# Two table transfers moved three places back in the load queue of a hybrid encoder layer

## The edit

The two table loads are issued after `fetch(7)` instead of ahead of `fetch(5)`. No transfer is added or dropped, and no other engine's program changes.

```diff
+TABLES_AFTER = 7
...
                 for c in chunks:
                     fetch(c)
-            sp.dma_start(con[:], consts).then_inc(const_in, 16)
-            sp.dma_start(par[:, P_G2:], params[:, P_G2:]).then_inc(params_in, 16)
             for c in range(5, CHUNKS):
                 fetch(c)
+                if c == TABLES_AFTER:
+                    sp.dma_start(con[:], consts).then_inc(const_in, 16)
+                    sp.dma_start(par[:, P_G2:], params[:, P_G2:]).then_inc(params_in, 16)
                 if c == RESIDUAL_AFTER:
```

## What the kernel has to compute

```python
h = rmsnorm(x, norm1_g)
u = h @ w_in                                   # 2048 x 5120: value, gate, q, k, v
a = silu(layernorm(dwconv31(val * sigmoid(gate))))
b = softmax-weighted sum of three dilated windows over q, k, v (8 heads of 128)
x = x + concat([a, b]) @ w_out                 # 2048 x 2048
h2 = rmsnorm(x, norm2_g)
x = x + (silu(g) * v) @ w_down                 # [g|v] = dwconv3(h2 @ w_up), 2048 x 11264, 5632 x 2048
```

## The kernel as it stood

| | us |
|---|---|
| median of 3 runs | 708.13 |
| lowest and highest of them | 705.58, 708.16 |
| profiled execution, its own time | 707.1 |
| span of its slowest core (core 4) | 705.3 |
| span of its fastest core (core 1) | 697.8 |

### Its profile

One profiled execution on the slowest core, in us unless ns is written; L12 is line 12 of the kernel. 1 busy time (PEld: TensorE's weight loads), 2 busy tenths in 40 slices (PEclk: granted clock), 3 DMA queues, 4 the chain that ended last, 5 costly groups with the idle time before them and its releaser, 6 DMA issues.

```text
span 705.3 us, 8475 instructions; the slowest of 8 cores (697.8 to 705.3 us)
## 1 busy us (share of the span) xinstructions
PE 673.3 (95%) x3010; PEld 453.4 (64%) x3010; DVE 586.1 (83%) x848; ACT 554.2 (79%) x878; POOL 0.2 (0%) x4
## 2 busy tenths in 40 slices
PE   9999999999999999999989999999999889889886
PEld 5877777777778887655656666666665445445543
DVE  4578789898977645789989999999998888888985
ACT  4665968888767645679989999999997878788883
POOL 0000000000000000000000000000000000000000
PEclk9999999999999999999999999999999999999999
DMA  8996765755643899999999999999999999999992
GB/s 217 335 324 227 239 203 179 225 193 184 226 133 119 307 291 301 322 343 331 342 348 341 325 344 344 343 335 330 346 336 348 339 335 336 347 339 333 344 331 77
DMA packets 29815, 203.91 MB, mean 289 GB/s; under 512 B 3467, under 2 KB 3467, under 8 KB 6155
## 3 DMA queue, kind: packets, MB, share of 16 engines
q1 hardware_dynamic: 29773, 203.37, 86.3%
HBM read 202.83 MB, written 0.52 MB: 288 GB/s over the span
## 4 chain that ended last, share of the span: by engine, by line
PE 42%; DMA 29%; DVE 17%; ACT 8%; issue 3%; SPq 1%; ACTq 0%; DVEq 0%
DMA w_raw<-w_up_dram 19%; DVE w_low L820 14%; PE acc L1127 8%; PE acc L1129 8%; PE acc L1128 8%; DMA w_raw<-w_in_dram 5%; DMA w_raw<-w_down_dram 5%; ACT w_high L527 5%; PE side L1127 4%; PE side L1128 4%; PE side L1129 4%; PE acc L1371 2%; ACT up_conv L527 1%; DVE up_conv L966 1%; ACT up_middle_tap L527 1%
## 5 line engine op out<-in xcount | busy, mean ns | idle before, releaser
L820 DVE TENSOR_TENSOR w_low<-w_raw,w_high 128x1024 fp32r<-128x1024 f32 x373 | 439.1, 1220 | 85.3 <-ACT w_high L527 83.2
L527 ACT ACTIVATE w_high<-w_raw 128x1024 fp32r<-128x1024 f32 (+1 forms) x377 | 383.0, 1055 | 86.9 <-PE acc L1129 32.1
L1127 PE MATMUL side<-w_high,h_high 128*66 128x512 f32 (+1 forms) x448 | 179.0, 400 | 10.6 <-DVE w_low L820 10.3
L1128 PE MATMUL side<-w_low,h_high 128*66 128x512 f32 (+1 forms) x448 | 176.6, 394 | 0.0
L1129 PE MATMUL side<-w_high,h_low 128*66 128x512 f32 (+1 forms) x448 | 176.2, 393 | 0.0
L1127 PEld LDWEIGHTS side<-w_high,h_high 128*66 128x66 f32 (+1 forms) x448 | 62.9, 140 | 60.9 <-DVE w_low L820 25.8
L1127 PE MATMUL acc<-w_high,h_high 128*128 128x512 f32 x240 | 94.4, 393 | 0.1
L1129 PE MATMUL acc<-w_high,h_low 128*128 128x512 f32 x240 | 93.6, 390 | 0.0
L1128 PE MATMUL acc<-w_low,h_high 128*128 128x512 f32 x240 | 93.5, 390 | 0.0
L1129 PEld LDWEIGHTS side<-w_high,h_low 128*66 128x66 f32 (+1 forms) x448 | 62.9, 140 | 41.0 <-issue 0.4
L1128 PEld LDWEIGHTS side<-w_low,h_high 128*66 128x66 f32 (+1 forms) x448 | 63.0, 141 | 35.6 <-issue 0.4
(11 more groups left out here) (157 smaller groups left out, 567.4 us busy)
## 6 DMA issues: line engine op xcount, KB each, us to landing
w_raw<-w_up_dram SPq DMA_DIRECT2D x88, 1024.0 KB, 29.8
w_raw<-w_down_dram SPq DMA_DIRECT2D x42, 1024.0 KB, 32.4
w_raw<-w_in_dram SPq DMA_DIRECT2D x38, 1024.0 KB, 6.6
w_raw<-w_out_dram SPq DMA_DIRECT2D x16, 1024.0 KB, 8.9
x_first<-x_t_dram SPq DMA_DIRECT2D x4, 512.0 KB, 9.8
w_raw<-w_in_dram SPq DMA_DIRECT2D x4, 512.0 KB, 11.2
x_raw<-x_t_dram SPq DMA_DIRECT2D x4, 512.0 KB, 23.5
w_raw<-w_down_dram SPq DMA_DIRECT2D x3, 512.0 KB, 31.8
```

Of the source, the lines that this page charges most:

```text
L527: return nc.scalar.activation(*args, **kwargs)
L820: v.tensor_tensor(w_low[:, u % SPLITS, :], raw(u // 2)[:, HALF * half:HALF * (half + 1)], w_high[:, u % SPLITS, :].bitcast(F32), ALU.subtr ...
L1127: mm(bank, high(j), wh, start=first and j == 0, stop=False)
L1128: mm(bank, high(j), wl, start=False, stop=False)
```

## Measured

The edit hardly moved the run time (-0.32%).

| | before | changed |
|---|---|---|
| median of 20 runs, us | 708.18 | 706.05 |
| ratio, 95% interval | | 0.9968 (0.9955 to 0.9982) |
| slowest core of the profiled execution, us | 705.3 | 703.2 |

The change makes the kernel 0.32% faster, 2.3 us, where 2.4 us were forecast. The medians are over all runs, disturbed ones too, and the ratio is over the undisturbed ones.

The account below looks back on a forecast made before the run. It took late data to bound the start, PE the middle and transfers the end. From 707.6 us, 2.4 us less for the earlier chunk 5, nothing added for later tables or SP's queue, all kept, gave 705.2, range 703.2 to 708.2.

Parts of the forecast that it names:

- The tables' time in the line: Load queue ahead of chunk 5: without the tables there, chunks 5, 6 and 7 land 2.4 to 3.0 us earlier.
- The two other prices: Tables' cost in the queue: 6.2 us with a fixed part per load in series, 2.2 us with the variable part alone.
- Chunk 5 not issued sooner, line not dry: SP's queue, 15 to 24 us: chunk 5's issue stays at 24.12, loads remain under way, the whole 2.4 to 3.0 arrives.
- ACT and DVE pass it on: Unit 10, after chunk 5: ACT starts earlier by the full shift, its 6.46 us wait shrinking to some 3.8; DVE follows.
- PE's hole: PE at units 12 and 13: 2.4 us won, nearly all the hole; at most 2.47 can be won on core 4.
- Tables in time: Tables land near 50.7, PE first reads the constants at 65.0: 14 us to spare, cost nothing.
- The slower rival: Tables landing after 65.0 make PE's unit 16 wait, 1 us per us; 711.1 if at 70.9; chance 0.05 with its kind.
- SP's queue: Issues behind chunk 7: the tables' end at 36.2, chunk 8's waits until 39.88 anyway; 3.7 us to spare, no cost.
- Kept to the end: Last stage, set by transfers: PE's progress opens it 2.4 us earlier, so it ends 2.4 us earlier.
- The hidden rival: End of the kernel: chunk 5 comes earlier but the end stays, 707.6 us; chance 0.22 together with the half gain.
- Its second form: Load queue: tables behind chunk 5 still share with it, half the shift, 1.2 us, 706.4; within the 0.22.
- More than the hole: Core 3's 3.0 us and a slightly better last stage: 704.2 with 1 us more, 703.2 with 2; chance 0.11.

Follow-up runs that it names:

- the one run with short waits: Against the changed kernel, the tables are issued when chunk 12's slot is free, ahead of chunk 12; ratio to the kernel before 0.9974.
- the doubled line: Against the kernel before, both tables are loaded twice ahead of chunk 5, the second time into a buffer that nothing reads; ratio 1.0039.
- the changed kernel's second and third run: The changed kernel run again, unchanged, against the kernel before: ratios 0.9975 and 0.9983.

## Review

### Why the prediction was right

It gave 705.2 us (703.2 to 708.2) and a gain of 0.34%; measured are 706.05 and 0.32%, and 0.25% as the mean of three comparisons. Nothing larger than 0.5% either way, as its 0.77 said. Of the 0.85 us between forecast and measurement 0.6 are the start of the sum: 707.6 from four times, where the median of 20 is 708.18. Step by step:

1. The tables' time in the line, 2.4 to 3.0 us. Held, at the upper bound: 2.9 us on the mean of the first pair of traces ((a) 6.4 less 3.5) and 3.0 over all. The upper bound, bytes over the rate of the stretch, was the better one; the 2.4 from two landings on one core was the smallest of the eight cores (2.4 to 3.9, mean 3.1). The prediction took 2.4 for its sum, the smaller of its two bounds. 954 thousand bytes in 3.0 us are 318 GB/s. The two other prices that it named, 6.2 and 2.2 us, the first of them with a fixed part per load, are out.
2. Chunk 5 not issued sooner, line not dry. Held: issued at 24.05 on the mean of the cores, 24.17 before.
3. ACT and DVE pass it on. Held: ACT's wait is 3.43 us on core 4, where some 3.8 were forecast.
4. PE's hole. The mechanism held, that no more can be won than the hole; the size was somewhat high on the mean: waits of 1.66 us gone, and the mean's matmuls start 2.0 us earlier (67.40 to 65.39), on the latest core 2.3 (68.76 to 66.49). The other 0.9 us by which chunk 5 came earlier found no hole to close. On core 4 itself unit 14 came 3.27 us earlier, above the 2.47 called the most that could be won. That cap holds within an execution; across two, core 4 also had its chunk 5 issued 1.15 us sooner. The step missed the scatter of the cores, not the mechanism.
5. Tables in time. Held: parameters at 50.4, forecast 50.7, with PE's first read at 64.17. Where cover ends it was too cheap: "past that cover each us would cost one" isn't contradicted by the one run with short waits (0.60 us on the mean, no loss to be measured); with single waits of 3.3 to 5.0 and a mean of 3.1 us it was 1.7 (3.1 and 2.3 us for 3.1), by the clock, and not on every core alike. The slower rival was priced too low by the same term; it didn't come to bear at chunk 7.
6. SP's queue. Held, with a wrong size inside: the parameters' issue was counted with 3.4 us and took 0.64. Nothing hung on it.
7. Kept to the end. Held up to 278 us, then only in part. The residual's load, whose place is behind the attention, is issued 2.0 us earlier on the mean of the cores (279.8 to 277.8). From there on the slowest core, which sets the time, kept most of the gain as far as intervals of 1 us tell: 2.3, 1.8 and 1.2 us won in the three comparisons, and 2.8 us lost for the doubled line. The average core did not. Beside the changed kernel's second and third run every core's span is on record for both kernels: the mean of the eight spans fell by only 1.1 us (give or take 0.7) and 0.7 us (0.5), and it rose by 3.2 (0.8) for the doubled line and 2.4 (0.9) with the tables behind chunk 12, where the residual's load was issued 3.9 and 3.8 us later than in the kernel before. The single traces agree: the last stage, from the residual's load to the end, took 422.4 us on the mean of the cores before and 423.7 changed, on the second chip 426.9 and 429.2, and 428.1 in the third profile of the changed kernel beside 425.7 and 426.3 of the two kernels that move one table. So a part of what all cores win together, about half of it in the changed kernel, is given back in the last stage, in which the transfers are at their full rate. Between the cores of one execution it is otherwise: one that issues the residual's load 1 us later than another ends 1.2 us later (a straight line through the 112 cores of the 14 traces, each taken from the mean of its execution; give or take 0.2). Why is open; that the cores share what sets the rate of their transfers would fit both, but no run here shows it. "All kept" was too much, and that the forecast of the whole came out near is partly luck.

The hidden rival in its full form is against the evidence, then, since the gain came in all three comparisons; but its first mechanism, that the last stage finds its rate elsewhere, takes part of the gain of the average core. Its second form, that the tables still share the line with chunk 5, is out: chunk 5 came by the whole of their time earlier. "More than the hole" didn't show. No kernel tried beats the change by a margin that can be measured.

### What to carry to other kernels

Loads in one queue are a line, and what isn't needed soon should stand behind what is: ask for each load when its first reader comes, and move it back until its landing has some us to spare, but no further. The cost of a load in front is near its bytes over the rate of the stretch (954 thousand bytes, 3.0 us), and what can be won is no more than the hole in the engine that sets the stage, 2 us here. When the first late chunk is early, look at the next one: with only chunk 5 ahead of the tables, PE's waits fell from 1.66 to 1.29 us, with chunk 6 too to 0. And a gain at the start of a program isn't in full a gain at its end, where a later stage has a limit of its own.

### What was not expected of the hardware

- A wait of PE isn't priced by its length alone. Behind waits of 3.3 to 5.0 us for the constants the granted clock went to its lower level for some us on all five cores that had them, and in the kernel with the tables loaded twice also behind the two longest waits at unit 10, of 2.9 and 3.4 us (means of 0.84 and 0.66 from 55 to 60 us). Of eight shorter waits for the constants (0.3 to 2.1 us) it did so behind three, of 0.9, 0.9 and 1.2 us, and not behind those of 1.1, 1.7 and 2.1. Behind chunk 12, where all cores had waited, it cost another 2.3 us on the mean of the eight cores; 1.6 us where it fell for the shorter time, 3.2 for the longer. In the kernel before, the two waits of 0.5 and 1.5 us left it at 1.00 on all cores (means of 50 to 60 and 60 to 70 us). It also fell without a wait near 228 us on core 5 of the kernel before. What decides is open.
- An issue on SP took from 0.33 to 5.05 us in the first 60 us, the longest in the kernel with the tables loaded twice (4.20 on core 6, 5.05 on core 2); the same load of the parameters took 3.40 at 15.72 us and 0.64 at 30.44, and why isn't shown. The duration is no cost while SP has nothing else to issue.
- Executions of one kernel put the same core's loads of the start over 2 us apart; eight cores' means of a difference within the execution, such as from one landing to the next, repeat to some 0.5 us.
